# The prompt's expert rows dealt anew between projection and attention: 8 and 12 become 16 and 8

**Profiler page.** The page is one execution under the profiler, slowest core; times in us unless marked ns, Lnnn a source line. Parts: engine busy times, 40 slices in busy tenths (PEclk is TensorE's granted clock), DMA queues, the critical chain, the costliest instruction groups (busy, mean ns, idle before and its releaser), DMA issues. The chain is left out here.

```text
span 4349.4 us, 36790 instructions
## 1 busy us (share of the span) xinstructions
PE 3414.3 (79%) x10274; PEld 1713.8 (39%) x10274; DVE 3048.0 (70%) x7017; ACT 800.6 (18%) x1604; POOL 2673.5 (61%) x2632
## 2 busy tenths in 40 slices
PE   7866599566667763888888888888888888888877
PEld 1435354344444542333333333343333333333333
DVE  1237677688888867777777777777777777777774
ACT  0232111344444431111011011111111011111100
POOL 0000156566666634777777777777777777777775
PEclk9888799688888876999999999999999999999999
DMA  9320588988877767999999999999999999999998
GB/s 330 119 115 25 196 290 307 341 294 289 283 281 282 290 224 267 416 419 417 418 415 414 415 416 415 415 416 414 415 418 412 411 415 412 412 420 417 410 410 324
DMA packets 436080, 1500.23 MB, mean 345 GB/s; under 512 B 47316, under 2 KB 67796, under 8 KB 433620
## 3 DMA queue, kind: packets, MB, share of 16 engines
q0 software_dynamic: 368640, 1342.34, 78.5%
q1 hardware_dynamic: 51928, 128.60, 7.9%
q10 hardware_dynamic: 15360, 27.53, 1.7%
HBM read 1464.96 MB, written 33.33 MB: 344 GB/s over the span
## 5 line engine op out<-in xcount | busy, mean ns | idle before, releaser
L1696 PE MATMUL e_acc<-e_up,e_diag 128*128 128x512 f32 x4096 | 1950.6, 622 | 331.5 <-DMA e_up<-in_up,e_idx 229.3
L1599 DVE CUSTOM_DVE_ANT_0 e_down<-e_down,e_h_ps 128x1024 f32<-128x1024 f32 x1024 | 1244.0, 1219 | 666.9 <-DMA e_down<-in_down,e_idx 664.9
L1696 PEld LDWEIGHTS e_acc<-e_up,e_diag 128*128 128x128 f32 x4096 | 760.9, 195 | 1481.0 <-issue 814.6
L1526 POOL DMA_INDIRECT e_up<-in_up,e_idx x1024 | 1006.5, 983 | 332.4 <-issue 277.3
L1526 POOL DMA_INDIRECT e_down<-in_down,e_idx x1024 | 988.6, 965 | 354.6 <-issue 240.4
L272 POOL DMA_INDIRECT w_in_a<-in_up,a_idx_up x192 | 215.1, 1120 | 259.8 <-DVE sums L303 207.6
L546 PE MATMUL p_acc<-w_in_a,p_h1t 128*128 128x512 f32 x640 | 282.9, 601 | 44.7 <-DVEq L467 44.7
L1066 PE MATMUL a_turn<-ident_sb,a_prob 128*128 128x128 f32 x784 | 143.3, 322 | 192.7 <-ACT a_prob_t L798 161.0
L1239 ACT ACTIVATE e_gate_e<-e_best,e_neg_b 128x16 f32<-128x16 f32 x64 | 19.7, 307 | 1459.1 <-DVEq L1292 1459.1
L264 POOL DMA_INDIRECT w_in_a<-in_down,a_idx_down x192 | 230.2, 1199 | 75.0 <-issue 52.0
L303 DVE SCALAR_TENSOR_TENSOR sums<-w_in_a,a_wgt,sums 128x1024 f32<-128x1024 f32 x192 | 259.3, 1350 | 12.7 <-DMA w_in_a<-in_up,a_idx_up 4.5
(11 more groups left out here) (208 smaller groups left out, 3373.9 us busy)
## 6 DMA issues: line engine op xcount, KB each, us to landing
wm<-in_w_mod SPq DMA_DIRECT2D x12, 2048.0 KB, 9.1
w_in_a<-in_w_in SPq DMA_DIRECT2D x4, 4096.0 KB, 18.9
e_down<-in_down,e_idx POOLq DMA_INDIRECT x1024, 9.7
e_up<-in_up,e_idx POOLq DMA_INDIRECT x1024, 9.7
w_in_a<-in_w_query SPq DMA_DIRECT2D x1, 8192.0 KB, 26.6
p_xt<-in_x_t SPq DMA_DIRECT2D x10, 512.0 KB, 3.3
scratch_qt<-p_qk_t ACTq DMA_DIRECT2D x10, 512.0 KB, 3.0
a_q_t<-scratch_qt SPq DMA_DIRECT2D x20, 256.0 KB, 6.3
```

The source lines that it names most:

```text
L1526: pool.indirect_dma_start(ring, None, table, bass.IndirectOffsetOnAxis(ap=index, axis=0)).then_inc(landed, 16)
L1599: nc.vector.tensor_tensor_reduce(row, row, h2_ps[:], 1.0, 0.0, ALU.mult, ALU.add, dots[n % 2][:, s:s + 1]).then_inc(dotted, 1)
L1696: mm = nc.tensor.matmul(acc[t % 2][:, c * 512:(c + 1) * 512], diag[n % 2][:, s, :], up[:, r % RING, c * 512:(c + 1) * 512], start=n % PH = ...
```

**Starting point.**

| what | value |
|---|---|
| median of three runs | 4356.25 us |
| the profiled execution | 4351.26 us, span 4349.4 us |
| TensorE busy | 3414.3 us, 79% |
| VectorE busy | 3048.0 us, 70% |
| GpSimd busy | 2673.5 us, 61% |
| ScalarE busy | 800.6 us, 18% |
| sample's projection, starts of its first and last up-row on VectorE | 545.7 to 781.6 us |
| sample's attention, starts of its first down-row and last up-row | 795.8 to 1637.5 us |

**Reference program.**

```python
h = x * (1 + sc1) + sh1
x = LN1(alpha * x + (1 + gt1) * token_mixer(h))   # w_in projection, two kinds of attention, w_out
h = x * (1 + sc2) + sh2
x = LN2(alpha * x + (1 + gt2) * peer(h))

def peer(h):                     # per token: 8 heads, 16 experts each = 128 rows of each table
    idx, gate = product_key_top16(h @ w_query)
    act = gelu(sum(expert_down[idx] * h, -1))
    return sum((gate * act)[..., None] * expert_up[idx], over heads and experts)
```

**Change tried.** Sixteen instead of eight rows of each kind go to each projection tile, and eight instead of twelve to each half of an attention tile. The order of rows within a projection tile is written anew; the rings keep their sizes. In attention each head now has one row of each kind, where heads had one and two in turn. The totals stay: 4 x 16 + 8 x 8 = 128 rows.

```diff
-PROJ_CHUNK, ATT_CHUNK = 8, 12
+PROJ_CHUNK, ATT_CHUNK = 16, 8
 assert 4 * PROJ_CHUNK + 8 * ATT_CHUNK == PH * TOPK
...
-    SIDE_ORDER = ("d0 d1 d2 d3", "u0 u1 d4 d5", "u2 u3 d6 u4 d7 u5 u6 u7")
+    SIDE_ORDER = ("d0 d1 d2 d3", "u0 d4 u1 d5 u2 d6 u3 d7",
+                  "u4 d8 u5 d9 u6 d10 u7 d11 u8 d12 u9 d13 u10 d14 u11 d15 u12 u13 u14 u15")
...
-                            rows.gather_down(pool, io, b, i, int(what[1]))
+                            rows.gather_down(pool, io, b, i, int(what[1:]))
                         elif more:
-                            rows.gather_up(pool, io, *before, int(what[1]))
+                            rows.gather_up(pool, io, *before, int(what[1:]))
...
-            add_rows(0, 8)
+            add_rows(0, 5)
             for c in range(2):
                 read_mix(last, c)
             residual(last)
-            add_rows(8, 10)
+            add_rows(5, 7)
             layer_norm(last)
-            add_rows(10, ATT_CHUNK)
+            add_rows(7, ATT_CHUNK)
```

More of the change, by code:

```diff
@@ L476, in side_rows @@
                         if what[0] == "d":
-                            rows.dot_row(dve, b, i, int(what[1]))
+                            rows.dot_row(dve, b, i, int(what[1:]))
                         elif more:
-                            rows.add_row(dve, *before, int(what[1]))
+                            rows.add_row(dve, *before, int(what[1:]))
                 before = (1 - b, i if b else i - 1)
```

**Estimate beforehand.** VectorE and DMA were taken to bound projection, VectorE and the chain of scores, mask, exponent, turn and sum attention. Cost 127 us less 111 us back gave 16 us slower: 4372 us, range 4322 to 4425 us.

**Effect.** Slower: a run takes 1.9% more time than it did.

The changed kernel takes 4439.93 us (median of four runs, 4432.08 to 4447.39) beside 4356.41 us before: a ratio of 1.0192, 95% interval 1.017 to 1.0215. It is 83.5 us slower; the spans of the two profiled executions differ by 80.8 us.

| stage | before | after | difference |
|---|---|---|---|
| up to the first load of the sample's attention | 783.2 us | 951.4 us | +168.2 us |
| the sample's attention | 863.8 us (783.2 to 1647.0) | 773.9 us (951.4 to 1725.3) | -89.9 us |
| the rest | 2702.4 us | 2704.9 us | +2.5 us |

What follows compares the result with a forecast made beforehand.

Steps and rivals of the forecast that it cites:

- That 20 us of VectorE work move from each attention tile to each projection tile, and nothing is saved: Both stages: eight rows of each kind move per tile, 20 us of VectorE work on either side, none saved in total.
- That TensorE set the projection's pace before and would lose it: Projection: TensorE, busy without a gap, sets tiles of about 31.6 us; VectorE would then need 45 us, above TensorE's 32.
- I estimate 48 us with rings of four: Projection: a tile grows from about 31.6 to 48 us, as VectorE needs 45 us and the DMA engines bind about as much.
- The other two terms: Projection tile: VectorE's 25 + 20 = 45 us, and the DMA engines' 28 us plus 20 us for 16 more gathers.
- That the first tile would cost nothing: Projection: the 16 us more are counted in seven tiles only, because the first has no up-rows.
- The tail's 15 us: End of projection: sixteen up-rows remain after the last tile instead of eight, costing 15 us.
- The whole cost: Projection: 112 us from seven tiles and 15 us from the tail, about 127 us.
- That attention gives back less than VectorE is relieved of: Attention: not all of 20 us per tile returns, as VectorE already idles in a chain that rows filled; 111 us back.
- 7 us for the tail: Attention: 7 us come back from the shorter tail, beside 104 us from eight tiles.
- The way to the other side: Both stages: attention returns 151 us, projection costs 109 us; 42 us faster, 4314 us; faster by over 0.2% had chance 0.25.

**Why the prediction was wrong.**

**The main cause.** The projection lost 168 us where 127 us were forecast, attention gave back 90 us instead of 111 us, and the kernel is 83.5 us slower instead of 16 us. Two thirds of the miss thus lie in the projection. What the forecast lacked in the projection is GpSimd: it has to issue 32 row gathers in a tile instead of 16, at 1.17 us each and some 0.30 us between them, and this queue is full for 47 of the tile's 52.0 us. With the up-rows loaded by plain transfers from SyncE, all bytes kept, the tile fell to 46.6 us, the projection's loss to 123 us and the kernel from 4439.9 to 4390.5 us; with half of the bytes and all gathers the tile stayed at 49.1 us. So of the 20.4 us by which a tile grew (31.6 to 52.0 us), taking half of the gathers from GpSimd removes 5.4 us. The other 15.0 us come without it, with VectorE busy 255 of 280 us and the DMA engines at a share of 1.00; that much the forecast had. An attention tile gave back 11.8 us: below its 101.8 us lay a floor of 86.0 us, which stays where VectorE works only 64 of a row's 1024 columns.

**That 20 us of VectorE work move from each attention tile to each projection tile, and nothing is saved: right.** VectorE's busy time in seven attention tiles fell from 603.5 to 465.8 us, 19.7 us a tile, and its total stayed at 3048 and 3049.5 us.

**That TensorE set the projection's pace before and would lose it: right.** It was busy without a gap and is now busy 197 of 312 us, at a granted clock of 0.81 instead of 1.00. It waits for the rotations that stand between VectorE's rows (L498 signals a finished rotation), 83 us in six tiles:

```profile
L556 PE MATMUL p_tr<-ident_sb,p_proj 128*128 128x128 f32 x78 | 18.3, 383 | 96.3 <-DVEq L498 82.9 <-DVE p_qk_t L511 13.3
```

The lower clock does not set the tile, since TensorE is idle for 115 of the 312 us.

**The failing step: "I estimate 48 us with rings of four", from VectorE's 45 us and 48 us of bytes. GpSimd was left out of the sum.** The tile takes 52.0 us. The trace of the kernel before held the number. In its projection a gather took 1.23 us, with 0.30 us of issue ahead of most, in these rows of 168 us (594 to 762 us):

```profile
L272 POOL DMA_INDIRECT p_up<-in_up,p_idx_up x42 | 51.8, 1233 | 48.0 <-DVE sums L303 37.3 <-issue 10.7
L264 POOL DMA_INDIRECT p_down<-in_down,p_idx_down x40 | 49.1, 1229 | 14.8 <-issue 10.7 <-POOL p_idx_up L257 4.2
```

32 x (1.23 + 0.30) = 49 us, and the index copies with their waits come on top. GpSimd's busy share looked harmless (100 of 150 us), but all of that work was to be doubled, and the issue gaps are not counted as busy. The other two terms held: the changed tile has VectorE busy for 43.8 us where 45 us were reckoned, and with VectorE's rows cut to 64 columns the tile took 46.1 us at a DMA share of 1.00, where the bytes were put at 48 us. They were not the highest limit: half of the bytes took only 2.9 us off the tile.

**The first tile and the tail.** That the first tile would cost nothing was wrong: the first weighing, the small VectorE instruction that opens each tile's up-rows, comes 8.7 us later. Relieving GpSimd of the up-rows left 8.4 us of this, and cutting VectorE's rows to 64 columns left 4.5 us, so about half of it hangs on VectorE's work on twice the down-rows. The tail's 15 us came out at 16.8 us. The whole cost was put at 127 us and measured 168 us. With GpSimd relieved it measured 123 us, but that this is so near to 127 us is partly luck: a tile took 46.6 instead of 48 us and the tail 9.8 instead of 15 us, against the first tile's 8.4 us.

**That attention gives back less than VectorE is relieved of: right in kind, 111 us forecast, 89.9 us measured.** The term was 13 us a tile in eight tiles and 7 us for the tail; it was 11.8 us in the seven steady ones, 3.6 us in the first, and 3.4 us came from the tail. The first tile fell from 91.7 to 88.1 us; with VectorE's rows cut to 64 columns it still took 86.2 us. Of the 62 us by which the net of the two stages missed the forecast (16 us against 78 us), 21 us are attention's, 31 us the seven projection tiles', 9 us the first tile's and 2 us the tail's. Where the rest went is seen in what VectorE's masks waited for in the seven tiles. Before, after, and with the rows cut to 64 columns:

```profile
L920 DVE CUSTOM_DVE_ANT_0 a_prob<-a_score,a_mask_a 128x1024 f32<-128x1024 f32 x56 | 68.1, 1216 | 0.6 <-PE a_score L1057 0.2
L920 DVE CUSTOM_DVE_ANT_0 a_prob<-a_score,a_mask_b,a_neg_sink 128x384 f32<-128x384 f32 x54 | 33.1, 614 | 30.2 <-PE a_score L1057 27.7 <-DVE a_merged L954 2.5
```

```profile
L921 DVE CUSTOM_DVE_ANT_0 a_prob<-a_score,a_mask_a 128x1024 f32<-128x1024 f32 x56 | 68.2, 1217 | 25.5 <-PE a_score L1058 25.3
...
L921 DVE CUSTOM_DVE_ANT_0 a_prob<-a_score,a_mask_b,a_neg_sink 128x384 f32<-128x384 f32 x54 | 33.2, 614 | 57.7 <-PE a_score L1058 55.2 <-DVE a_merged L955 2.5
```

```profile
L921 DVE CUSTOM_DVE_ANT_0 a_prob<-a_score,a_mask_a 128x1024 f32<-128x1024 f32 x56 | 68.3, 1220 | 91.1 <-PE a_score L1058 90.9
...
L921 DVE CUSTOM_DVE_ANT_0 a_prob<-a_score,a_mask_b,a_neg_sink 128x384 f32<-128x384 f32 x54 | 33.3, 617 | 138.6 <-PE a_score L1058 136.0 <-DVE a_merged L955 2.5
```

VectorE's waits for TensorE's scores grow from 28 to 80 to 227 us: of the 138 us that VectorE was relieved of in seven tiles, 53 us became such waits. With VectorE's rows cut to 64 columns a tile still takes 86.0 us. So from 101.8 us about 15.8 us could come back by taking row work from VectorE, and the change got 11.8 us of them. That run leaves the gathers, their bytes and 0.2 to 0.3 us per row on VectorE in place, so what would come back without them is not shown.

**The way to the other side,** that attention gives back 18 us a tile and the projection goes no higher than VectorE's 45 us, was closed at both ends: 18 us a tile are more than that floor of 86.0 us leaves, and GpSimd's gathers hold the projection tile above 45 us. Even relieved of 16 of its 32 gathers the projection tile took 46.6 us, and even with VectorE's rows almost gone the changed kernel took 4350.4 us against 4354.8 us.

What stays open: GpSimd's queue (47 to 49 us of a tile), the DMA engines (about 46 us) and VectorE (44 us busy) lie so close that relieving any one of them gave back only 3 to 6 us, and how much of the 52.0 us comes from their waits for each other was not shown. The profile calls 8 us of GpSimd's waits in six tiles "remote", and no run took them apart.

**What to carry to other kernels.**

Before work is moved into a stage with slack, each engine that carries it needs its own sum there, with the gaps of its queue: GpSimd's 16 gathers at (1.23 + 0.30) us fitted into a tile of 31.6 us, while 32 of them need 49 us, more than VectorE's 44 us or the bytes' 46 us, though its busy share of 100 in 150 us looked like room. And what a stage gives back for relieved work is bounded by its next limit; leaving most of VectorE's work on it out in one run shows that floor (86.0 us here, under 101.8 us), and could be done before anything is moved.

**What the runs showed of the hardware.**

A gather instruction of GpSimd took 0.94 us when VectorE's row operations were cut to 64 columns (0.28 and 0.23 us each), and 1.17 us on average beside whole rows (1.29 and 1.22 us each); the index copies went from a median of 0.65 and 1.03 us down to 0.20 us in the same run. So VectorE's row operations lengthen what GpSimd does beside them, and part of their cost is paid again in GpSimd's queue: 0.23 us on each of 32 gathers is 7 us of a tile. The Trainium skill, in SBUF — State Buffer, section "Who interferes with whom", says that a VectorE instruction with two SBUF inputs contends with a GpSimd instruction that reads SBUF, and that descriptor generation, by inference, needs the write interface that such an instruction leaves alone. The trace agrees with the first for the index copies. The gathers themselves were lengthened by 0.23 us, which the second alone would not lead one to expect; a gather in this kernel also reads its row numbers from SBUF, and no run parts this reading from the descriptors.

With the up-rows' transfers issued by SyncE, each took 0.33 us of its time, and together with GpSimd's other gathers they kept the DMA engines at 382 GB/s:

```profile
L280 SPq DMA_DIRECT2D p_up<-in_up x128: 327/328/637, 525.4 to 898.7; - x128
```

The Trainium skill's DMA: Bandwidth & Descriptors, section "SWDGE vs HWDGE vs iDMA", says that transfers issued from SyncE have their descriptors made in hardware and are immune to VectorE's locking GpSimd out of SBUF in its two-port mode. The run agrees as far as it goes: the up-rows' issue took 0.33 us (median) beside the same VectorE row operations that lengthened the gathers; whether these use that mode no run shows.
